# Expert weights of a decoder layer loaded two units per transfer in the loop's middle rounds, and nine zero products at the start

### Which function is being tuned?

```python
h = rms_norm(x); z = h @ w_in
x = x + (sigmoid(gate_a) * (y_a @ w_branch_mla) + sigmoid(gate_b) * (y_b @ w_branch_dsa)) @ w_out
# feed-forward with experts
top_logit, top_e = top_k(t @ router_w + router_b, 4); gate = softmax(top_logit)
for each block of tokens of one expert e:
    gu  = xb @ w_gate_up[e] + b_gate_up[e]          # 1024 -> 2048
    glu = min(gu[:, :1024], 7); lin = clip(gu[:, 1024:], -7, 7)
    y   = (glu * sigmoid(1.702 * glu) * (lin + 1)) @ w_down[e] + b_down[e]
x = rms_norm(x + sum of gate * y)
```

### Which lines change?

In rounds 2 to 14 all twelve places are loaded as six pairs, and in round 1 the places 10 and 11 as one. A pair is one DMA of 4 MB into two slots. It is issued when both slots are free (the wait is for the second place's unit), and it raises the semaphore of the first slot alone. TensorE's wait for the second place of a pair becomes a wait on a constant that no longer tells of that place's own load; the wait for the first place stands ahead of it. `ORDER` swaps two slots so that each pair's second slot has the higher number, and the two down units of the first item, which now go to the swapped slots, are issued in swapped order. The program opens with nine zero products instead of seven. The argument `final` only selects the count in the last even item.

```diff
-ORDER = (6, 7, 1, 8, 2, 3, 4, 9, 10, 5, 0, 11)
+ORDER = (6, 7, 1, 8, 2, 3, 4, 9, 5, 10, 0, 11)
...
+        def landed_expert(eng, j, place, final=False):
+
+            k = place % SLOTS_W
+            slot = ORDER[k]
+            alone = 1 if k == SLOTS_W - 1 else 2
+            if k % 2 == 0:
+                eng.wait_ge(raw_in[slot], 16 * j + (16 * (place // SLOTS_W + 1) + arrived(slot)))
+            elif isinstance(j, int) and j + place // SLOTS_W == 0:
+                eng.wait_ge(raw_in[slot], 16 + arrived(slot))
+            else:
+                eng.wait_ge(raw_in[slot], 16 * (alone + 1 if final and place >= 0 else alone) + arrived(slot))
             return raw[:, slot, :]
...
             sp.wait_ge(br_ok, 2 * KC)
+            load_down(0, 1, ORDER[9])
+            used_up(sp, 11)
             load_down(0, 0, ORDER[8])
-            used_up(sp, 11)
-            load_down(0, 1, ORDER[9])
...
+                def load_pair(k, src):
+                    sp.wait_ge(used, SLOTS_W * j + (k + 2 - SLOTS_W))
+                    a, b = ORDER[k], ORDER[k + 1]
+                    sp.dma_start(raw[:, a:b + 1:b - a, :], src).then_inc(raw_in[a], 16)
+
+                def gate_up_pair(e, b):
+                    return w_gu_v[e, b].rearrange("p (s n) -> p s n", s=2)
+
+                def down_pair(e):
+                    return w_dn_v[e].rearrange("b p n -> p b n")
...
+                else:
+                    load_pair(0, gate_up_pair(even, 1))
+                    load_pair(2, down_pair(even_last))
...
-                    for u in range(DN_UNITS):
-                        load(10 + u, load_gate_up, even_next, u)
+                    load_pair(10, gate_up_pair(even_next, 0))
+                else:
+                    load_pair(4, gate_up_pair(odd, 0))
+                    load_pair(6, gate_up_pair(odd, 1))
+                    load_pair(8, down_pair(even))
+                    load_pair(10, gate_up_pair(even_next, 0))
...
-            open_clock(7)
+            open_clock(9)
```

More of the change, by code:

```diff
@@ L469, in arrived @@
             return 16 * (FRONT_LOADS[slot] + (2 if slot == (U_WO + 1) % RING else 0))
-        def landed_expert(eng, j, place):
-            slot = ORDER[place % SLOTS_W]
-            eng.wait_ge(raw_in[slot], 16 * j + (16 * (place // SLOTS_W + 1) + arrived(slot)))
+        def landed_expert(eng, j, place, final=False):
[8 more added lines that the diff above has]
+                eng.wait_ge(raw_in[slot], 16 * (alone + 1 if final and place >= 0 else alone) + arrived(slot))
             return raw[:, slot, :]
@@ L482, in landed_part @@
             elif c % each == 0:
-                landed_expert(eng, j, place)
+                landed_expert(eng, j, place, True)
         def units_through_gate_up(i):
@@ L620, in load_round @@
                         load_halves(2 + u, lambda at: w_dn_v[even_last, u, :, at])
-                else:
+                elif last:
                     load(0, load_gate_up, even, 2)
@@ L632, in load_round @@
                         load_parts(10 + u, lambda at: w_dn_v[odd, u, :, at])
-                else:
+                elif opening:
                     for u in range(GU_UNITS):
-                        if opening and 4 + u in HALVED:
+                        if 4 + u in HALVED:
                             load_halves(4 + u, gate_up_of(odd, u))
@@ L1100, in scatter, with gate_up @@
                     mm.then_inc(scat_ps, 1)
-            def gate_up(j, odd, u, parted=False):
+            def gate_up(j, odd, u, parted=False, final=False):
                 i = 2 * j + odd
@@ L1114, in gate_up @@
                 place = u if first else UNITS * odd - DN_UNITS + u
-                w = raw[:, ORDER[place % SLOTS_W], :] if parted else landed_expert(pe, j, place)
+                w = raw[:, ORDER[place % SLOTS_W], :] if parted else landed_expert(pe, j, place, final)
                 last = u == GU_UNITS - 1
@@ L1134, in gate_up, with down @@
                 mm.then_inc(used, 1)
-            def down(j, odd, u, parted=False, chunks=range(4)):
+            def down(j, odd, u, parted=False, chunks=range(4), final=False):
                 i = 2 * j + odd
@@ L1231, in item @@
                 i = 2 * j + odd
-                gate_up(j, odd, 0)
+                gate_up(j, odd, 0, final=final)
                 turn_scatter(i - 2)
-                gate_up(j, odd, 1)
+                gate_up(j, odd, 1, final=final)
                 scatter(i - 2)
-                gate_up(j, odd, 2)
+                gate_up(j, odd, 2, final=final)
                 if final:
@@ L1239, in item @@
                     spread_gain()
-                gate_up(j, odd, 3)
+                gate_up(j, odd, 3, final=final)
                 if final:
@@ L1243, in item @@
                 next_tokens(i)
-                down(j + (odd - 1), 1 - odd, 0)
+                down(j + (odd - 1), 1 - odd, 0, final=final)
                 turn(i)
                 turn_tokens(i + 1)
-                down(j + (odd - 1), 1 - odd, 1)
+                down(j + (odd - 1), 1 - odd, 1, final=final)
             with pe.Fori(1, pairs - 1) as j:
```

### What does the profiler show before the change?

The page is one execution under the profiler, slowest core; times in us unless marked ns, Lnnn a source line. Parts: engine busy times, 40 slices in busy tenths (PEclk is TensorE's granted clock), DMA queues, the critical chain, the costliest instruction groups (busy, mean ns, idle before and its releaser), DMA issues.

```text
span 1103.9 us, 13223 instructions
## 1 busy us (share of the span) xinstructions
PE 1070.5 (97%) x5100; PEld 464.0 (42%) x5100; DVE 278.1 (25%) x653; ACT 168.3 (15%) x356; POOL 22.7 (2%) x45
## 2 busy tenths in 40 slices
PE   9999999999999999999999999999999999999997
PEld 6588785633333333333333333333333333233333
DVE  2086431332222222222222222222222111122122
ACT  2154430210001100100010000000000000000112
POOL 0221100000000000000000000000000000000000
PEclk9999999999999999999999999999999999999999
DMA  9935437899999999999999999999999999999996
GB/s 367 379 129 204 174 153 295 336 420 428 433 428 432 432 429 434 429 432 432 430 434 429 433 431 429 434 429 433 431 430 434 428 433 431 430 433 428 433 426 272
DMA packets 38372, 432.19 MB, mean 392 GB/s; under 512 B 4296, under 2 KB 6736, under 8 KB 12112
## 3 DMA queue, kind: packets, MB, share of 16 engines
q1 hardware_dynamic: 38208, 431.65, 92.5%
q10 hardware_dynamic: 144, 0.26, 0.1%
HBM read 430.84 MB, written 1.05 MB: 391 GB/s over the span
## 4 chain that ended last, share of the span: by engine, by line
PE 63%; SPq 24%; DMA 11%; issue 1%; DVE 1%; ACT 0%; another core or an unknown queue 0%; DVEq 0%; ACTq 0%
PE bank L1126 25%; SPq L531 12%; PE bank L1149 10%; DMA raw<-in_w_gate_up 9%; PE bank L664 8%; SPq L534 7%; SPq L600 5%; PE bank L668 4%; PE bank L691 4%; PE bank L1098 3%; PE bank L1024 3%; PE bank L942 2%; DMA raw<-in_w_down 2%; PE bank L949 1%; PE bank L744 1%
## 5 line engine op out<-in xcount | busy, mean ns | idle before, releaser
L1126 PE MATMUL bank<-raw,xT 128*64 128x512 f32 x2048 | 461.8, 597 | 23.8 <-DMA raw<-in_w_gate_up 22.9
L1126 PEld LDWEIGHTS bank<-raw,xT 128*64 128x64 f32 x2048 | 140.3, 137 | 315.7 <-issue 256.7
L1149 PE MATMUL bank<-raw,actT 128*64 128x512 f32 x992 | 225.0, 596 | 0.0
L1149 PEld LDWEIGHTS bank<-raw,actT 128*64 128x64 f32 x992 | 68.9, 137 | 127.3 <-issue 120.1
L1847 DVE TENSOR_TENSOR gub<-bank,bias_gu 128x512 f32<-128x512 f32 x64 | 43.9, 685 | 160.5 <-PE bank L668 160.4
L1795 DVE TENSOR_SCALAR gated<-cst,posc,gates 128x128 f32<-128x128 f32 x60 | 18.1, 343 | 261.1 <-PE bank L1098 261.1
L1854 DVE COPY ev_gu<-bank 128x512 f32<-128x512 f32 x32 | 22.1, 691 | 228.2 <-PE bank L1126 228.2
L1461 ACT COPY ev_gu<-bank 128x512 f32<-128x512 f32 x32 | 18.7, 585 | 361.7 <-PE bank L1126 361.7
L664 PE MATMUL bank<-hT,front_raw 128*128 128x256 f32 x256 | 58.6, 382 | 0.0
L1024 PE MATMUL bank<-x_res,onehot 128*64 128x512 f32 x248 | 58.5, 592 | 0.0
L1098 PE MATMUL bank<-ev,gated 64*128 64x512 f32 x232 | 57.6, 615 | 0.0
(11 more groups left out here) (267 smaller groups left out, 594.6 us busy)
## 6 DMA issues: line engine op xcount, KB each, us to landing
raw<-in_w_gate_up SPq DMA_DIRECT2D x122, 2048.0 KB, 43.5
raw<-in_w_down SPq DMA_DIRECT2D x58, 2048.0 KB, 44.1
raw<-in_w_gate_up SPq DMA_DIRECT2D x11, 1024.0 KB, 7.6
front_raw<-in_w_in SPq DMA_DIRECT2D x5, 2048.0 KB, 22.4
raw<-in_w_down SPq DMA_DIRECT2D x6, 1024.0 KB, 9.1
raw<-in_w_down SPq DMA_DIRECT2D x12, 512.0 KB, 18.7
front_raw<-in_w_branch_mla SPq DMA_DIRECT2D x1, 2048.0 KB, 7.7
front_raw<-in_w_branch_dsa SPq DMA_DIRECT2D x1, 2048.0 KB, 7.7
```

Of the source, the lines that this page charges most:

```text
L1126: mm = pe.matmul(GU[pair][half * SLOTS:(half + 1) * SLOTS, :], xT[:, c, b, :], w[:, at:at + BLK], start=u == 0 and k == 0, stop=last and k ...
L1149: mm = pe.matmul(DN[half * SLOTS:(half + 1) * SLOTS, :], actT[:, c, u, :], w[:, at:at + BLK], start=u == 0 and c == 0, stop=u == DN_UNITS ...
```

### How long did it take before?

| | |
|---|---|
| median of the runs | 1104.85 us |
| the profiled execution's own time | 1105.68 us |
| its span, first to last instruction | 1103.9 us |
| TensorE busy, by the profile's model | 1070.5 us (97%) |
| DVE, ACT, POOL busy | 278.1, 168.3, 22.7 us |
| bytes read from HBM over the span | 430.84 MB, 391 GB/s on average |
| chain that ended last, by engine | TensorE 63%, SP's queue 24%, DMA 11% |

### Faster or slower?

Change in run time: +0.2%.

The changed kernel takes 1107.99 us (median of ten runs, 1106.82 to 1108.93); the kernel before takes 1105.27 us beside it (ten runs, 1104.22 to 1108.11). The ratio is 1.002, 95% interval 1.0012 to 1.0029: 0.2% slower, a real difference, but under the 0.5% that the prediction counts as a change. The profiled execution took 1107.14 us (span 1105.3), at the low end of its kernel's runs, while that of before lay 0.4 us above its median; so the two traces differ by only 1.46 us and the medians by 2.7.

What follows compares the result with a forecast made beforehand. The weight stream bounds the expert stage, with TensorE close behind and ending together with it from 1035.07 us. Lag +3.2, transfers -0.8 and products +0.1 give +2.5 us on 1104.85: 1107.3 us, range 1103.0 to 1111.5.

Steps and rivals of the forecast that it cites:

- The forecast's case: Whole kernel: no change that can be told, sign on the slow side, 1107.3 us; chance 0.66.
- The lag of the last pair: Places 10 and 11 of round 14: second unit starts 3.9 us later, less 0.7 given back, +3.2 us.
- Fewer transfers: Weight stream: 79 transfers fewer at 0.01 us each, rows staying at 16 KB; -0.8 us, ends 0 and -4.3.
- a rate off 431 GB/s in the middle: Stream in mid-loop: sign of a wrong prediction, which expected units still 4.85 us apart at 431 GB/s.
- Two more zero products: Program opening: first matmul at most 0.5 us late, or up to 1.0 us won by earlier clock; taken +0.1 us.
- a first real matmul before 4.87 us: Program opening: sign of a wrong prediction, the first real matmul starting earlier than today's 4.87 us.
- Later issue, slots and order: Load queue and slots: waiting for both slots is hidden by queued loads, swapped units land long before use; cost 0.
- The rival of the down pairs: Down pairs: rows 2 MB apart load slower, +13 us with 0.25 us a unit, 1120 us; chance 0.07.
- The two rivals of dear transfers: Stream: each transfer saved wins 0.055 us (-4.3 us, chance 0.15) or 0.17 us (-13.4 us, chance 0.05).

Runs made afterwards that it cites:

- the run with TensorE kept busy: Kernel before with only places 10 and 11 of round 14 as one load, plus 20 useless products ahead of TensorE's wait: 1108.45 us, ratio 1.003.
- the single pair: Kernel before with only places 10 and 11 of round 14 as one load, all others single: 1110.06 us, ratio 1.0045.

### Why was the prediction right, step by step?

The time was forecast at 1107.3 us with +2.5 us, and is 1107.99 with +2.2 by the ratio (1.3 to 3.2) or +2.7 by the medians. The forecast's case came true, its main mechanism is shown by experiments, and one of its small terms came out right only because a gain that it had excluded and a loss that it had set to nothing stood against each other.

- *The lag of the last pair* (+3.9, less 0.7 given back): 3.95 us and 0.91 us. One pair alone has it (the run with TensorE kept busy, +3.3 us), and without a pair in round 14 it is gone (ratio 1.0001). What is given back came from where the prediction looked: the 24, 16 and 48 matmuls of the tail take 5.20, 1.83 and 5.50 us from start to start, where the earlier trace rows give 5.52, 2.23 and 5.69, and the differences add up to 0.91.
- *Fewer transfers* (0.01 us each, -0.8 in all): the stream gained 0.97 us, in three parts. From place 3 of round 2 to the last pair, 152 units landed in 1035.03 - 295.96 = 739.07 us before, which is 9.725 us for two; pairs with rows of 16 KB land 9.717 us apart. A transfer saved is thus worth about 0.008 us, 0.6 us in that stretch, and the 0.01 us was right. The step that failed is the one beside it, that a pair keeps its rows at 16 KB: 25 of the stretch's 76 pairs are joined, and 25 x 0.032 = 0.8 us more. Together that is the 1.37 us by which the stretch is shorter after (737.70 us), and the 0.4 us lost at the first pairs leaves 0.97. Over all traces two single loads take 9.725 us, pairs with 16 KB rows 9.713 to 9.721 and joined ones 9.679 to 9.688 (9.704 in one, with a single late landing), so a saved transfer is worth 0.004 to 0.012 us. The sign that the prediction named as wrong, a rate off 431 GB/s in the middle, showed in small: 434 in the stretch, 0.2% by the landings.
- *Two more zero products* (+0.1): not measurable, -0.8 to +1.2 us. The sign that the prediction named as wrong, a first real matmul before 4.87 us, did not show (5.02). The 1 us by which the first stretch can differ was right in size, but it goes with the moment of the clock's rise, and that came at 4.10 to 7.11 us with seven products and at 4.96 to 6.84 with nine.
- *Later issue, slots and order* (0): the first three pairs land 14.3 to 15.2 us after issue, and no queue ran empty; 0.4 us were lost there all the same (0.55 in the mean of all traces), and why stays open.
- *The rival of the down pairs* fell: their rows lie 2 MB apart and they land at the same 9.717 us as gate_up pairs with 16 KB rows. The Trainium skill ("DMA: Bandwidth & Descriptors", Latency and other measured facts) gives, for copies between HBM tensors, lower rates where the partitions lie a large power of two apart; this case's trace shows that a large step between two rows of the same partition, with partitions 16 KB apart, costs nothing.
- *The two rivals of dear transfers* (-4.3 and -13.4 us) fell with the same pace. The Trainium skill (same page, Anatomy of one DMA) has a fixed cost of about 2 us beside the bytes of a transfer, stated for transfers issued from GpSimd, a limit that the prediction leaves out; in SP's queue, kept full, the runs show about 0.01 us of it.

What the prediction did not see is that the lag it priced could have been dearer. It took the wait ahead of a pair as harmless as long as the work behind it keeps its pace; the single pair showed that the wait's length also decides about the clock. In the changed kernel this cost nothing, because there the waits are short.

### What carries over to other kernels?

Joining two loads delays the first half's use by one load's time; in a steady stream this costs nothing, and at the last joined load it costs the consumer's whole time for the first half (here 3.95 us), so leave the last stretch in single loads, long enough for the consumer to win the lag back (here 0.2 to 1.0 us per 9.7 us of stream, the waits of one round). Joining gained little for the transfer saved (about 0.01 us) and some four times as much where the halves were neighbours at both ends and their rows grew (about 0.03 us), so lay them out as neighbours. Before you turn many short waits into a long one ahead of TensorE, look at the granted clock after it.

### What did the runs show of the hardware?

- Rows of 32 KB instead of 16 KB move 4 MB in 9.685 us instead of 9.717 (0.3%), in a queue that stays full for 700 us.
- An idle TensorE for 5.42 us, after 1024 us of nearly unbroken work, was followed by a granted clock of 0.50 over some 6.8 us and a unit that took 5.83 us instead of 3.65; the waits of about 1 us ahead of each pair left it at 1.00.
- TensorE's granted clock reached 1.00 at 4.10 to 7.11 us after the program's first instruction, over eleven executions, with seven opening products (4.10, 6.29, 7.08, 7.11) and with nine (4.96 to 6.84) alike. The first real matmuls started up to 0.99 us apart before it and 0.43 us behind it, and the first expert matmul 200 us later still shows it (210.85 to 211.94 us).
